# Two-dimensional query and key tiles in the grid attention of a hybrid encoder layer

## The edit

A query tile is now 8 grid rows by 16 columns (four of them, t, in a block), a key tile 16 rows (from 4 above the block to 4 below) by 8 columns (eight column groups). The outer query tiles take 3 key tiles, the inner ones 4. All grid steps of a block come before all its sliding-window steps. Queries are permuted as they leave PSUM; keys are kept in a ring of 32 grid rows (copied in one or two pieces); values and grid gates go through staging buffers `VS` out to memory (`vd`, `zd`) and come back regrouped. The tables number ten; in the first and last block of each four, each step's table comes back from memory and is multiplied by a row mask on VectorE. The value projection comes before the key projection in a block, and the gate projection of the grid is done one block ahead.

```diff
+NTN = 10
+NVR = 6
+NEAR = ((0, 1, 2), (1, 2, 3, 4), (3, 4, 5, 6), (5, 6, 7))
+TABLE = ((0, 1, 2), (3, 4, 5, 6), (3, 4, 5, 6), (7, 8, 9))
 def na_steps(i):
-    return [(-2, ("TN", T_IM2)), (-1, ("TN", T_M1)), (0, ("TN", T_0)), (1, ("TN", T_P1)), (2, ("TN", T_IP2))]
+    c, k = i % 4, i // 4
+    kind = "edge" if k % 4 in (0, 3) else "TN"
+    return [(cg, (kind, tb)) for cg, tb in zip(NEAR[c], TABLE[c])]
...
-        st = [(k, t, kind, jo) for t in range(4) for kind in range(2) for jo in range(len(steps(4 * k + t, kind)))]
+        st = [(k, t, kind, jo) for kind in range(2) for t in range(4) for jo in range(len(steps(4 * k + t, kind)))]
+        za = [("Z", k + 1, 0, t) for t in range(4)] if k < n_tb - 1 else []
+        zb = [("Z", k, 1, t) for t in range(4)]
...
+    exd = nc.dram_tensor("exd", [NTN, 128, 1024], BF16).ap()
+    vd = nc.dram_tensor("vd", [(n_own + 4) * 128, 520], BF16).ap()
+    zd = nc.dram_tensor("zd", [n_own * 128, 520], BF16).ap()
-    KA = sb("KA", [128, RING, 4, 128], BF16)
+    KA = sb("KA", [128, 4, 8, 32, 8], BF16)
-    VA = sb("VA", [128, RING, 8, 65], BF16)
+    VA = sb("VA", [128, NVR, 8, 65], BF16)
+    VS = sb("VS", [128, 2, 8, 65], BF16)
...
# PE, scores of the grid
-                        m = e.matmul(sc[:, c:c + 128], lhsT=KA[hf * 64:(hf + 1) * 64, ks, hh, :],
+                        m = e.matmul(sc[:, c:c + 128], lhsT=KA[hf * 64:(hf + 1) * 64, hh, o, r0:r0 + 16, :],
# ACT queue: values, gates and edge tables come back
+        def load_v(k, cg):
+            vi = 8 * k + cg
+            if vi >= NVR:
+                e.wait_ge(s_pv, C.step[last_use((vi - NVR) // 8, (vi - NVR) % 8)] + 1)
+            rows = vd[8 * k * 64:(8 * k + 16) * 64, :].rearrange("(r g c) d -> r g c d", g=8, c=8)
+            e.dma_start(out=VA[:, vi % NVR, :, :].rearrange("p a b -> p (a b)"),
+                        in_=rows[:, cg, :, :]).then_inc(d_v[vi % NVR], 16)
+        def load_gates(k, t):
+            stored(e, ("Z", k, 0, 3))
+            if k > 0:
+                e.wait_ge(s_oab, 2 * fin_index(k - 1, t, 1) + 2)
+            rows = zd[k * 512:(k + 1) * 512, :].rearrange("(r c x) d -> r c x d", c=4, x=16)
+            e.dma_start(out=sz[:, t, :, :].rearrange("p a b -> p (a b)"), in_=rows[:, t, :, :]).then_inc(d_sz[t], 16)
+        def load_edge(n):
+            if n < len(edge_steps):
+                k, t, _, jo = edge_steps[n]
+                if n >= 2:
+                    e.wait_ge(s_p, C.step[edge_steps[n - 2]] + 1)
+                e.dma_start(out=TNB[:, n % 2, :], in_=exd[TABLE[t][jo]]).then_inc(d_e[n % 2], 16)
...
# ACT: queries permuted, keys copied into the ring of 32 rows
-                e.mul(out=QA[:, k % 2, item[2], :], in_=bank[:, :], mul=0.125).then_inc(s_QA, 1)
+                e.mul(out=QA[:, k % 2, item[2], :].rearrange("p (c r x) -> p r c x", c=4, x=16),
+                      in_=bank[:, :].rearrange("p (r c x) -> p r c x", c=4, x=16), mul=0.125).then_inc(s_QA, 1)
+                for r0, rows, to in ka_copies(k, n_tb):
+                    e.copy(out=KA[:, item[2], :, to:to + rows, :].rearrange("p g r c -> p r g c"), ...
# DVE: edge steps, staging of values and gates
+            if ref[0] == "edge":
+                i = edge_step[k, t, kind, jo]
+                e.wait_ge(d_e[i % 2], 16 * (i // 2 + 1))
+                table = TNB[:, i % 2, :]
+                e.tensor_tensor(out=heads(table), in0=heads(table), in1=mask(mb[:]), op=ALU.mult).then_inc(s_tnb, 1)
...
+                n = C.stage[item]
+                stage_free(n)
-                e.tensor_copy(out=VA[:, slot_of(tiles(k)[item[2]]), :, 0:64],
-                              in_=bank[:, :].rearrange("p (a b) -> p a b", b=64)).then_inc(s_VA, 1)
+                e.tensor_copy(out=VS[:, n % 2, :, 0:64],
+                              in_=bank[:, :].rearrange("p (a b) -> p a b", b=64)).then_inc(s_st, 1)
# SP queue: staged rows go out, in the order of the items, between the weight loads
+        def store_rows(item):
+            e.wait_ge(s_st, n + 1)
+            e.dma_start(out=dst, in_=VS[:, n % 2, :, :].rearrange("p a b -> p (a b)")).then_inc(d_vs[n % 2], 16)
```

More of the change, by code:

```diff
@@ L68, in kv_items @@
     nt = 4 if 0 <= k < n_tb else 2
-    return ([("T", k, j) for j in range(4)], [("KA", k, mc) for mc in range(4)] + [("KB", k), ("VB", k)]
-            + [("VA", k, t) for t in range(nt)])
+    return ([("T", k, j) for j in range(4)], [("KA", k, mc) for mc in range(4)] + [("KB", k), ("VB", k)],
+            [("VA", k, t) for t in range(nt)])
 def q_items(k):
@@ L108, in work_order @@
     order += kv1[4:6]
[L109 to L115, removed]
+    tr, kv2, va2 = kv_items(-1, n_tb)
+    order += tr + kv2
+    for o, item in enumerate(va + va1 + va2):
+        order += [item, ("TN", o)]
+    order += [("Z", 0, 0, t) for t in range(4)] + q_items(0)
     nt2 = {k: (0 if k + 2 > n_tb else 2 if k + 2 == n_tb else 4) for k in range(n_tb)}
@@ L155, in work_order @@
             order += norms.get(si, [])
+            if si == 16:
+                i, last = 0, next(unit_of(f) for f in reversed(order) if unit_of(f))
+                while fills[i:] and unit_of(fills[i]) == last:
+                    i += 1
+                fills[i:i] = zb
             goal = total * (si + 1) / len(st)
@@ L210, with __init__ @@
 class Counts:
-    def __init__(self, order):
+    def __init__(self, order, n_tb):
+        self.ka = {}
+        self.stage = {}
+        ka = 0
         self.fill = {}
@@ L230, in __init__ @@
                     self.unit_end[u] = self.fill[item] + 1
+            if item[0] == "KA":
+                ka += len(ka_copies(item[1], n_tb))
+                self.ka[item] = ka
+            if item[0] == "VA" or item[0] == "Z" and item[2] == 0:
+                self.stage[item] = len(self.stage)
             if item[0] in ("Z", "G"):
@@ L241, in build @@
     order = work_order(n_tb)
-    C = Counts(order)
+    C = Counts(order, n_tb)
     def din(name, shape, dt=F32):
@@ L326, in build @@
     d_const, d_rp = sem("d_const"), sem("d_rp")
+    d_est = [sem("d_est%d" % s) for s in range(NET)]
+    d_e = [sem("d_e0"), sem("d_e1")]
+    d_mb = sem("d_mb")
+    d_vs = [sem("d_vs0"), sem("d_vs1")]
+    d_sz = [sem("d_sz%d" % t) for t in range(4)]
+    d_v = [sem("d_v%d" % s) for s in range(NVR)]
     d_wst = [sem("d_wst%d" % s) for s in range(5)]
@@ L360, in place, with stored, fin_index @@
         return {-1: 2, 0: 0, 1: 1}.get(k, k + 1)
+    edges = [k for k in range(n_tb) if k % 4 in (0, 3)]
+    edge_step = {}
+    for item in order:
+        if item[0] == "qk" and item[3] == 0 and item[1] in edges:
+            edge_step[item[1:]] = len(edge_step)
+    edge_steps = list(edge_step)
+    def stored(e, item):
+        n = C.stage[item]
+        for s in range(2):
+            e.wait_ge(d_vs[s], 16 * ((n - s) // 2 + 1))
+    def fin_index(k, t, kind):
+        return 8 * k + 4 * kind + t
     def x_index(k, t):
@@ L468, in turn @@
         def turn(item):
-            _, k, t = item
-            e.wait_ge(s_oab, 4 * (4 * k + t) + 4)
+            g = fin_index(*item[1:])
+            e.wait_ge(s_oab, 2 * g + 2)
             bank = bank_of(item)[:, :].bitcast(BF16)
-            for j in range(8):
-                m = e.transpose(out=bank[:, j * 128:(j + 1) * 128],
-                                in_=oab[:, j // 4, (j % 4) * 128:(j % 4 + 1) * 128], identity=idb[:])
+            for j in range(4):
+                m = e.transpose(out=bank[:, j * 128:(j + 1) * 128], in_=oab[:, g % 2, j * 128:(j + 1) * 128],
+                                identity=idb[:])
             m.then_inc(s_fill, 1)
@@ L504, in values @@
             st = steps(4 * k + t, kind)
[L505 to L506 removed]
+            if kind == 0:
+                vi = 8 * k + st[jo][0]
+                ks = vi % NVR
+                e.wait_ge(d_v[ks], 16 * (vi // NVR + 1))
+            else:
+                ks = slot_of(4 * k + t + st[jo][0])
+            if t == 0 and kind == 1 and jo == 0:
                 e.wait_ge(s_VB, k + 3)
[L508 removed]
             if jo == 0:
[L510 removed]
+                g = fin_index(k, t, kind)
                 if g > 0:
@@ L540, in pe_prog @@
             elif what == "KA":
-                if item[2] == 0:
+                if item[2] == 0 and k < 2:
                     e.wait_ge(s_hTa, 4 * (place(k) + 1))
@@ L557, in pe_prog @@
             elif what in ("VA", "Z"):
+                if what == "VA" and item[2] == 0 and k >= 2:
+                    e.wait_ge(s_hTa, 4 * (place(k) + 1))
+                    e.wait_ge(s_hTv, 4 * (place(k) + 1))
                 rows(item, hT[:, k % 3], unit_of_work(item), 0, 512)
@@ L587, in filled, with prepare @@
             return MM[n % NMM]
+        def load_v(k, cg):
[17 more added lines that the diff above has]
+                e.dma_start(out=TNB[:, n % 2, :], in_=exd[TABLE[t][jo]]).then_inc(d_e[n % 2], 16)
+        def prepare(k):
+            stored(e, ("VA", k + 1, 1) if k > 0 else ("Z", 0, 0, 3))
```

(121 more changed lines are left out.)

225 lines of the change are left out of this document (117 added, 108 removed).

## What the kernel has to compute

```python
GRID_W = 64; NA_KH_MAX = 8; NA_KW = 16; NA_HEADS = 8; HEAD_DIM = 64
h = rms_norm(x, g_pre) * (1 + scale) + shift
qa, ka, va, za, qb, kb, vb, zb, ga, gb = split(h @ w_in)
# neighbourhood attention, one grid row r, all 64 columns
r0 = clip(r - 4, 0, rows - 8)                 # 8 key rows r0 .. r0+7
c0 = clip(col - 8, 0, 64 - 16)                # 16 key columns c0 .. c0+15
oa = softmax(q . k_win / 8 + bias[h, dr, dc]) @ v_win
ob = sliding_window(qb, kb, vb, |t - s| <= 128, alibi, sink)
merged = sigmoid(ga) * ((oa * silu(za)) @ w_pa) + sigmoid(gb) * ((ob * silu(zb)) @ w_pb)
y = x + gate * rms_norm(merged @ w_out, g_post)
```

## Where the time went without the edit

| | before |
|---|---|
| median of 3 runs | 2757.95 us |
| profiled execution, its own time | 2755.62 us |
| its span, slowest core | 2754.1 us |
| PE busy | 2617.9 us, 95% |
| DVE busy | 1438.3 us, 52% |
| ACT busy | 1408.8 us, 51% |
| POOL busy | 676.0 us, 25% |
| chain of waits | PE 82%, DMA 9%, issue 3%, DVE 2% |
| moved by DMA | 470.79 MB, mean 171 GB/s |
| DMA busy share, 140 to 2650 us | 0.52 |

### Its profile

The page is one execution under the profiler, slowest core; times in us unless marked ns, Lnnn a source line. Parts: engine busy times, 40 slices in busy tenths (PEclk is TensorE's granted clock), DMA queues, the critical chain, the costliest instruction groups (busy, mean ns, idle before and its releaser), DMA issues.

```text
span 2754.1 us, 60365 instructions; the slowest of 8 cores (2730.4 to 2754.1 us)
## 1 busy us (share of the span) xinstructions
PE 2617.9 (95%) x20400; PEld 1277.6 (46%) x20400; DVE 1438.3 (52%) x2499; ACT 1408.8 (51%) x2094; POOL 676.0 (25%) x992
## 2 busy tenths in 40 slices
PE   6789799999999999999999999999999899999977
PEld 3444344444444454445444444444444444444433
DVE  1355355565645555555555565555555555556553
ACT  3455355554555545455555545554555455555532
POOL 1012222231322222222223232222222222313222
PEclk9999899999999999999999999999999999999989
DMA  9665954554555454445454544555454545444444
GB/s 276 166 181 142 217 190 158 188 167 157 182 163 196 154 187 158 159 158 185 165 180 170 175 167 161 182 161 190 154 180 156 164 161 181 159 172 152 156 138 134
DMA packets 91349, 470.79 MB, mean 171 GB/s; under 512 B 10776, under 2 KB 10904, under 8 KB 68016
## 3 DMA queue, kind: packets, MB, share of 16 engines
q1 hardware_dynamic: 53472, 323.79, 35.0%
q0 software_dynamic: 25488, 99.10, 12.9%
q10 hardware_dynamic: 12096, 44.05, 4.9%
HBM read 424.92 MB, written 57.18 MB: 175 GB/s over the span
## 4 chain that ended last, share of the span: by engine, by line
PE 82%; DMA 9%; issue 3%; DVE 2%; POOL 1%; ACT 1%; SPq 0%; DVEq 0%; POOLq 0%; ACTq 0%
PE MM L443 34%; PE MM L435 21%; PE MM L568 10%; DMA y<-xr 5%; PE OB L518 5%; PE S L493 4%; DMA wbuf<-wu 2%; PE S L498 2%; PE MM L452 2%; PE MM L473 1%; PE MM L554 1%; DVE xr L826 1%; PE MM L464 1%; DMA hT<-w_ada 1%; ACT PT L665 1%
## 5 line engine op out<-in xcount | busy, mean ns | idle before, releaser
L443 PE MATMUL MM<-hT,wbuf 128*128 128x512 bf16 (+1 forms) x4720 | 1117.0, 381 | 19.1 <-DMA wbuf<-wu 14.3
L665 ACT ACTIVATE PT<-S 128x1024 bf16<-128x1024 f32 x650 | 664.2, 1022 | 291.1 <-PE S L498 148.8
L443 PEld LDWEIGHTS MM<-hT,wbuf 128*128 128x128 bf16 x4720 | 424.5, 98 | 490.4 <-issue 55.0
L648 ACT ACTIVATE th<-MM 128x512 f32<-128x512 f32 x480 | 286.2, 596 | 503.4 <-PE MM L443 372.9
L706 DVE TENSOR_TENSOR PT<-PT,TN 128x1024 bf16<-128x1024 bf16 x350 | 280.1, 801 | 397.0 <-ACT PT L665 394.7
L435 PE MATMUL MM<-wbuf,hT 128*128 128x512 bf16 x1952 | 462.8, 381 | 5.6 <-DMA wbuf<-wu 4.1
L933 POOL TENSOR_TENSOR mT<-m 128x512 bf16<-128x512 f32 x160 | 213.2, 1332 | 567.1 <-DVE m L807 566.0
L929 POOL TENSOR_TENSOR oab<-otmp,sz 128x256 bf16<-128x256 f32 x320 | 220.0, 708 | 442.1 <-DVE otmp L733 441.6
L706 DVE TENSOR_TENSOR PT<-PT,TS 128x1024 bf16<-128x1024 bf16 x230 | 183.7, 799 | 255.8 <-ACT PT L665 255.5
L568 PE MATMUL MM<-oT,wbuf 128*128 128x512 bf16 x1280 | 315.3, 380 | 0.0
L435 PE MATMUL MM<-wbuf,mT 128*128 128x512 bf16 x1280 | 306.0, 383 | 9.8 <-POOL mT L933 5.8
(11 more groups left out here) (81 smaller groups left out, 1941.7 us busy)
## 6 DMA issues: line engine op xcount, KB each, us to landing
wbuf<-win_bf SPq DMA_DIRECT2D x152, 1024.0 KB, 5.5
wbuf<-win_bf SPq DMA_DIRECT2D x152, 768.0 KB, 5.0
xs<-xe ACTq DMA_DIRECT2D x84, 512.0 KB, 4.7
xr<-xe POOLq DMA_DIRECT2D x80, 512.0 KB, 5.4
y<-xr POOLq DMA_DIRECT2D x80, 512.0 KB, 6.1
wbuf<-win_bf SPq DMA_DIRECT2D x19, 512.0 KB, 6.9
wbuf<-wu POOLq DMA_DIRECT2D x8, 1024.0 KB, 13.6
win_bf<-wbuf SPq DMA_DIRECT2D x8, 1024.0 KB, 10.1
```

Source lines behind the costliest of these rows:

```text
L443: m = e.matmul(bank[:, 0:ntok], lhsT=ws[:, kc, c0:c0 + 128], rhs=src[:, kc, 0:ntok], start=(kc == 0), stop=(kc == 7))
L648: e.activation(out=th[:, i % 2, :], in_=bank[:, :], func=AF.Tanh, scale=0.5).then_inc(s_th, 1)
L665: e.activation(out=PT[:, n % NPT, :], in_=S[:, :], func=AF.Exp).then_inc(s_exp, 1)
```

## Timing with the edit

Slower: a run takes 4.9% more time than it did.

The change makes the kernel slower: 2894.39 us median against 2757.38 us, ratio 1.049 with a 95% interval of 1.0465 to 1.0515.

A forecast was written before the change was run, and what follows sets the result against it. The prediction took TensorE to bound the kernel: 2758 us, less 100 us (95 for 130 steps, 5 for waits), plus 24 us (12 preamble, 12 steady state), gives 2682 us, range 2640 to 2735 us.

The forecast's parts named there:

- -100 us: Whole kernel: 95 us saved by 130 fewer grid-attention steps, plus 5 us from shorter waits of the value matmuls.
- +24 us: Costs set against the gain: about 12 us in the preamble and 12 us in steady state.
- That TensorE bounds the kernel and that its steps are worth their time: Whole kernel: TensorE busy 95% of the span; 130 grid steps fewer save 95 us.
- the 0.81 us from the busy sums: Grid-attention steps: TensorE busy time per step, 105 us for 130 steps, called an upper bound because group tails overlap.
- 5 us for those: Value matmuls' waits for the previous tile's normalization, 34.3 us: may shrink by 5 us with more projection work beside each step.
- The projections between the steps stay: Between attention steps: projections remain, so all 95 us saved lie on the critical path.
- The preamble: mis-sized: Preamble, DMA the limit: three more 512 KB bias tables and ten value rows through two staging buffers cost about 12 us.
- Traffic through memory in the steady state: Steady blocks: values, gates and edge tables through memory; late transfers hold back VectorE's emptying of projection banks, 12 us.
- The way to the other side: No gain of 2%: late staging and edge tables cost 3 us a block, not 0.6; about 2730 us; within 2%: 0.25.

## Looking back

### Why the prediction was wrong

**The measured cause.** The change costs 4.9% mainly because of where it puts the work between the steps, not because of its tiles or its traffic. Two hand-overs in each block had nothing to cover them. The first output projection came right after the last gated half, so it waited for `mT`, the merged halves (2.4 us a block on core 3); before, the four grid query projections QA had stood between them. And the gate projection ZB of the sliding window was put in the middle of the output projections (two halves, OUT0 and OUT1, a weight unit each). There it took the third weight buffer, so that the weights of the query projection QB could be fetched only when OUT0 was done with: in one steady block the load was issued only at 1192.42 us, as OUT0's last matmuls ended, and landed 4.7 us later, while TensorE waited 2.5 us. Behind seven in ten of these waits (184 of 265 on the eight cores) the clock fell to half, 1.2 GHz, and a group of eight matmuls took 3.3 us instead of 1.9. With the four ZB items alone moved ahead of the output projections, the kernel took 2744 to 2756 us instead of 2894 us, ratio to before 0.9965 instead of 1.049, both waits were gone, and the blocks took 124.3 instead of 132.2 us.

**The sum that the runs give**, by ratios over 2757 us:

- the removed steps alone, -115 us: the kernel before with 130 grid steps left out, 0.9583;
- the place of ZB in the order of work, +145 us: the change, 1.049, against the change with ZB moved, 0.9965; 16 x 7.9 = 127 us of it lie in blocks 2 to 17;
- the edge tables (those of the first and last block of each four, fetched anew for each step), +56 us: ZB moved, 0.9965, against the same with the edge tables and their masks left out, 0.9761;
- the rest, +49 us: 0.9761 against 0.9583; 38.6 us of it lie in the preamble, ahead of the first exp of an attention step, and about 13 us in blocks 0 and 1.

Together that is +135 us. The forecast had -100 us for the first, +24 us for the last two, and nothing for the second. Without the second the time is what the change with ZB moved measured, 2744 to 2756 us, still above the forecast's range of 2640 to 2735 us: the other terms, mis-sized, made "no change" of the gain, and the place of ZB made a loss of it.

**That TensorE bounds the kernel and that its steps are worth their time: right, but low.** The forecast took 95 us for 130 steps. The kernel before with 130 steps left out and nothing else changed won 115 us, 0.88 us a step. So the 0.81 us from the busy sums was no upper bound, as the forecast called it. The blocks of that kernel are also even (121.5 us nearly throughout, where before every fourth took 132 us), so waits went with the steps. The forecast counted 5 us for those and was too low, but on the safe side.

**"The projections between the steps stay": the step that failed.** The forecast put all 95 us on the critical path for that reason. The projections stay in number, not in place. The new order was in the diff, and the forecast priced none of its hand-overs. It could have: each projection unit occupies one of three weight buffers from its first to its last use, and the list of work items shows OUT0 and OUT1 both open with ZB between them. The missing term was +145 us, larger than all terms of the forecast taken together.

**The idle stretch costs more than its length.** The forecast had no term for the clock. Two kernels show the price of the hand-over of `mT`; both had QB moved early, and only one had ZB between the last gated half and the first output projection. Without ZB there the wait measured 2.9 us a block, and with ZB there a block was 4.3 us shorter. Time at the half clock rose from 82-106 us before the change to 218-256 us after it.

**The preamble: mis-sized.** Forecast 12 us, measured 40 us by which the first exp of an attention step came later (144.2 to 184.7 us). Four grid-gate projections moved ahead of it, which are worth about 7 us of TensorE at the full clock; TensorE waited 13.2 us because values and gates waited for the two staging buffers; it waited another 14.8 us for ScalarE, which stood between two query projections waiting for the stores and issuing the first loads; and its clock was lower. Starting these loads behind the QB projection moved the stop and gained nothing (2899 against 2897 us). The staging buffers came back late for two reasons that the trace shows. SyncE, which issues the stores, first waited 51.3 us for a weight transfer, so the rows that VectorE began to stage at 109.9 us were sent off only at 115.9 us. And a 1 MB write-back of weights is issued 0.4 us ahead of that store, and VectorE gets its buffer back 9.7 us after the store was issued. The Trainium skill ("DMA: Bandwidth & Descriptors", section "Queues, rings and completion order") says that an SDMA engine consumes descriptors in ring order, though a later one may finish its write first; by that the value store would start behind the write-back. No run here separates this from the general load of the transfers.

**Traffic through memory in the steady state: right as a worry about edge tables only.** The forecast gave values, gates and edge tables together 12 us. Without the edge tables the blocks were as short as those of the old layout with the steps cut (121.7 against 122.0 us), and TensorE waited 4.5 us in 2 ms for the staging, so values and gates cost next to nothing there; the edge tables cost 56 us in all. The forecast's reason was that a late transfer holds back VectorE. It did, by 131 us for tables, but also by 120 us for staged rows without harm to TensorE, so this reason alone does not give the price.

**The way to the other side** named in the forecast was that staged rows and edge tables would arrive late behind the 1 MB weight loads, 3 us a block and 2730 us in all. It was not the one that happened. A weight transfer did come late in each block, but because its buffer was still in use.

**Still open:** how the preamble's 40 us divide between the write-back, the two staging buffers, the issuing of the loads by ScalarE and the lower clock; how the 56 us divide between fetching the edge tables and multiplying them; how the 145 us divide between the two hand-overs; why the clock fell behind some waits and not others.

### What to carry to other kernels

When a change reorders work on a busy engine, write down the new order of one steady block and check two things at every boundary: what stands between a producer on a slow engine and its consumer, and in which buffer each streamed unit lands and who holds it until then. Price each bare hand-over at its wait plus, as an upper figure, the matmuls behind it at half clock: here two waits of 2.3 and 3.1 us a block cost 145 us, more than the 115 us that the removed work had won. A move that fills one gap can open another (QB taken away from behind the transpositions opened a wait of 6 us a block), so count the gaps again after every move.

### What the runs showed of the hardware

In a TensorE stream that is otherwise busy, two idle stretches of 2.5 us were each followed by a stretch with a granted clock of 0.56, a mix of 1.2 and 2.4 GHz. It depends on more than the single wait. Between 500 and 2640 us on the eight cores the clock fell right behind 184 of 265 such waits (2.3 and 3.1 us on average), behind all 128 waits of 4.7 to 9.5 us for `hT`, the transposed input, in the kernel with QB early and ZB ahead of the last H unit, and behind 7 of the 109 idle stretches of 1 to 2 us after the change. Before the change it had fallen mostly in the preamble (0.93 in 70 to 140 us) and the tail (0.86 in 2650 to 2755 us), with 0.99 between them. Values and gates that leave as rows of 1,040 bytes and come back regrouped, 404 transfers of 130 KB a core, left no mark on the steady blocks. With them and the edge tables the DMA share of core 3 in 500 to 2640 us was 0.62, against 0.50 before.
